# Seven block products for each tile pair of four feed-forwards, in four chunks, with the low parts of the inner tiles made on VectorE

**Profiler page.** How to read it: one execution, slowest core, us unless ns; L and a number is a source line. 1 busy time by engine, 2 the same in 40 slices (tenths; PEclk the granted TensorE clock), 3 DMA queues, 4 the chain that set the end, 5 groups by cost and what they waited for, 6 DMA issues and landing times. The chain is left out here.

```text
span 3583.7 us, 41702 instructions
## 1 busy us (share of the span) xinstructions
PE 3504.6 (98%) x15716; PEld 2778.8 (78%) x15740; DVE 1573.3 (44%) x2139; ACT 1285.5 (36%) x1802; POOL 443.9 (12%) x366
## 2 busy tenths in 40 slices
PE   9999999999999999999999999999999999999998
PEld 7787788877778886888876688887888886688886
DVE  3386433356643334333366733325333256733335
ACT  4243422234532224332343533225332333533324
POOL 0000111000211100221000022102221000022102
PEclk9999999999999999999999999999999999999999
DMA  4201233222022331333220233313333220133322
GB/s 146 88 1 30 82 94 103 103 71 77 30 82 94 101 104 59 96 97 110 81 72 18 65 96 97 116 57 97 97 96 107 82 84 18 53 95 99 111 71 77
DMA packets 78029, 292.06 MB, mean 81 GB/s; under 512 B 8656, under 2 KB 11472, under 8 KB 77648
## 3 DMA queue, kind: packets, MB, share of 16 engines
q1 hardware_dynamic: 77328, 289.31, 25.3%
q10 hardware_dynamic: 576, 1.05, 0.1%
HBM read 288.22 MB, written 2.10 MB: 81 GB/s over the span
## 5 line engine op out<-in xcount | busy, mean ns | idle before, releaser
L157 DVE TENSOR_TENSOR w_low<-w_raw,w_high 128x1024 fp32r<-128x1024 f32 (+4 forms) x513 | 672.5, 1311 | 1524.3 <-ACT w_high L152 1524.2
L191 PE MATMUL bank<-x_high,w_high 128*128 128x512 f32 x2856 | 1119.1, 392 | 18.8 <-DVE w_low L157 9.2
L193 PE MATMUL bank<-x_high,w_low 128*128 128x512 f32 x2856 | 1112.2, 389 | 0.0
L192 PE MATMUL bank<-x_low,w_high 128*128 128x512 f32 x2856 | 1111.9, 389 | 0.0
L152 ACT CAST w_high<-w_raw 128x1024 fp32r<-128x1024 f32 (+4 forms) x513 | 555.0, 1082 | 846.9 <-PE bank L193 838.9
L191 PEld LDWEIGHTS bank<-x_high,w_high 128*128 128x128 f32 x2856 | 536.5, 188 | 144.1 <-DVE w_low L157 14.0
L193 PEld LDWEIGHTS bank<-x_high,w_low 128*128 128x128 f32 x2856 | 536.3, 188 | 111.9
L192 PEld LDWEIGHTS bank<-x_low,w_high 128*128 128x128 f32 x2856 | 536.5, 188 | 111.3 <-issue 1.7
L191 PE MATMUL bank<-hidden_high,w_high 128*128 128x512 f32 x1056 | 410.8, 389 | 0.0
L192 PE MATMUL bank<-hidden_low,w_high 128*128 128x512 f32 x1056 | 410.8, 389 | 0.0
L193 PE MATMUL bank<-hidden_high,w_low 128*128 128x512 f32 x1056 | 410.8, 389 | 0.0
(11 more groups left out here) (543 smaller groups left out, 3473.5 us busy)
## 6 DMA issues: line engine op xcount, KB each, us to landing
w_raw<-in_stream SPq DMA_DIRECT2D x381, 512.0 KB, 3.5
w_raw<-in_stream SPq DMA_DIRECT2D x96, 704.0 KB, 4.0
w_raw<-in_stream SPq DMA_DIRECT2D x16, 384.0 KB, 3.1
w_raw<-in_stream SPq DMA_DIRECT2D x4, 576.0 KB, 3.7
dft_positions<-in_dft SPq DMA_DIRECT2D x2, 1024.0 KB, 4.7
w_raw<-in_stream SPq DMA_DIRECT2D x16, 128.0 KB, 2.0
out<-result SPq DMA_DIRECT2D x4, 512.0 KB, 2.7
h<-in_x ACTq DMA_DIRECT2D x4, 256.0 KB, 6.3
```

Source lines behind the costliest of these rows:

```text
L157: self.nc.vector.tensor_tensor(self.lo[:, j % 2, 0:size], self.raw[:, j % RAW_SLOTS, 0:size], self.hi[:, j % 2, 0:size].bitcast(F32), ALU. ...
L191: nc.tensor.matmul(out, lhs[0], rhs[0], start=start, stop=False)
L192: nc.tensor.matmul(out, lhs[0], rhs[1], start=False, stop=False)
L193: return nc.tensor.matmul(out, lhs[1], rhs[0], start=False, stop=stop)
```

**Timings so far.**

| | before |
|---|---|
| time, median of 3 runs | 3580.78 us (3578.96 to 3585.59) |
| the profiled execution: its own time, its span | 3585.51 us, 3583.7 us |
| mean granted clock of TensorE | 0.992 of full speed |
| TensorE matmul busy | 3504.6 us (98%), 15716 matmuls |
| TensorE weight load busy | 2778.8 us (78%) |
| VectorE busy | 1573.3 us (44%) |
| ScalarE busy | 1285.5 us (36%) |
| GpSimd busy | 443.9 us (12%) |
| DMA | 292.06 MB, mean 81 GB/s |

**Task.**

```python
def swiglu_2(x, w_gate, w_up, w_down):
    return (jax.nn.silu(x @ w_gate) * (x @ w_up)) @ w_down

for i in range(DEPTH):          # DEPTH is 2
    h = h + 0.5 * swiglu_2(rmsnorm(h, ffn1_norm[i]), ffn1_w_gate[i], ffn1_w_up[i], ffn1_w_down[i])
    ...
    h = h + 0.5 * swiglu_2(rmsnorm(h, ffn2_norm[i]), ffn2_w_gate[i], ffn2_w_up[i], ffn2_w_down[i])
    ...
```

**Change tried.** For the first two inner tiles a stage works as before (`CLASSIC`). For each of the other twenty, the gate tile and the up tile make a 2 by 2 block matrix with the two halves of the width, and the activations make another of the two halves of the width by the two halves of the tokens (256 each). The product is made of seven block products of 4 width tiles and 256 tokens instead of eight, with the Winograd form of Strassen's sums: four sums of weight blocks for each pair and four sums of activation blocks for each stage are made on VectorE, and partial results are copied out of the banks by ScalarE and added by VectorE. Each of the seven weight blocks (`unit`) is split into high and low parts, in six slots. The inner width is worked in chunks of 6, 6, 5 and 5 tiles; after each chunk its share of the down projection is added to the residual, so that 6 tiles of the hidden parts are kept in place of 22. The low part of a hidden tile is made on VectorE. The stage's loops are unrolled.

```diff
+HALF = T // 2
+CHUNKS = (6, 6, 5, 5)
+CLASSIC = 2
+UNITS = 6
 # TensorE
+                def product(f, kind, bank, high, low, start):
+                    u = unit_at(f, kind)
+                    pe.wait_ge(S.unit_low, 7 * strassen(f) + kind + 1)
+                    for q in range(HALF_T):
+                        whi, wlo = (w[:, u, q * P:(q + 1) * P] for w in (uhi, ulo))
...
+                        nc.tensor.matmul(bank, whi, high[:, q, :], start=first, stop=False, skip_group_check=True)
+                        nc.tensor.matmul(bank, whi, low[:, q, :], start=False, stop=False, skip_group_check=True)
+                        mm = nc.tensor.matmul(bank, wlo, high[:, q, :], start=False, stop=last, skip_group_check=True)
+                    mm.then_inc(S.used, 1)
+                def pair(f):
...
+                    product(f, 0, a, C.xhi[:, upper, left], C.xlo[:, upper, left], True)
+                    product(f, 1, e, C.xhi[:, lower, left], C.xlo[:, lower, left], True)
+                    pe.wait_ge(S.copied, 4 * g + 1)
+                    product(f, 2, a, thi[:, T2, :, :], tlo[:, T2, :, :], False)
+                    product(f, 3, b, thi[:, T1, :, :], tlo[:, T1, :, :], True)
+                    pe.wait_ge(S.copied, 4 * g + 2)
+                    product(f, 4, a, thi[:, T3, :, :], tlo[:, T3, :, :], False)
+                    pe.wait_ge(S.copied, 4 * g + 3)
+                    product(f, 5, b, C.xhi[:, lower, right], C.xlo[:, lower, right], False)
+                    pe.wait_ge(S.copied, 4 * g + 4)
+                    product(f, 6, a, thi[:, T4, :, :], tlo[:, T4, :, :], False)
...
+                for c, n in enumerate(CHUNKS):
+                    for f in range(max(CLASSIC, first_pair(c)), first_pair(c + 1)):
+                        pair(f)
+                    down(c, 0, range(0, n - 1))
+                    down(c, 1, range(0, 3))
+                    down(c, 0, range(n - 1, n))
+                    down(c, 1, range(3, n))
+                    for d in range(2, DT):
+                        down(c, d, range(n))
 # ScalarE, start of a stage
+                for t in range(DT):
+                    at = x_upper if t < HALF_T else x_lower
+                    nc.scalar.activation(at[:, t % HALF_T, :], C.h[:, t, :], ACT.Identity,
+                                         scale=norm(t)).then_inc(S.x_made, 1)
+                high(2, 2)
+                rstd_chain(nc, C, act, S, C.bank[summed or 6])
+                silu(0)
+                sums_high(T1)
+                sums_high(T3)
+                high(3, 3)
...
 # ScalarE, one pair
+                        if f > CLASSIC:
+                            act.wait_ge(S.added, 3 * strassen(f))
+                        copy_out(f, 1, bank[0], p1)
+                        if f > first_pair(c) and f > CLASSIC:
+                            silu(f - 1)
+                        unit(f, 6)
...
+                            act.wait_ge(S.used, 7 * strassen(f) + 2)
+                            unit(f + 1, 0)
+                        copy_out(f, 3, bank[0], u2)
+                        if not last:
+                            unit(f + 1, 1)
+                        copy_out(f, 4, bank[1], p5)
...
+                            unit(f + 1, 2)
+                        if f > CLASSIC:
+                            act.wait_ge(S.hid_ready, f)
+                        copy_out(f, 5, bank[0], u3)
+                        if not last:
+                            unit(f + 1, 3)
+                        if f > first_pair(c) and f > CLASSIC:
+                            hidden_high(f - 1)
+                        if not last:
+                            unit(f + 1, 4)
+                            unit(f + 1, 5)
 # GpSimd
-                    nc.gpsimd.tensor_tensor(hlo[:, at, :], hidden[:, u % 2:u % 2 + 1, :],
-                                            hhi[:, at, :].bitcast(F32), ALU.subtract).then_inc(S.hid_low, 1)
 # VectorE, start of a stage: the four sums of activations and their low parts (128x2048 each),
 # the sums and low parts of the first weight units; then one pair
+                        unit(f, 5)
+                        unit(f, 6)
+                        if not last:
+                            sum_one(f + 1)
...
+                        gate_left(f)
+                        if not last:
+                            sum_three(f + 1)
+                            unit(f + 1, 0)
+                        if f > first_pair(c) and f > CLASSIC:
+                            hidden_made(f - 1)
+                        if not last:
+                            sum_two(f + 1)
+                            unit(f + 1, 1)
+                            sum_four(f + 1)
+                            unit(f + 1, 2)
+                            unit(f + 1, 3)
...
+                        up_right(f)
+                        if not last:
+                            unit(f + 1, 4)
+                        gate_right(f)
+                        if f > first_pair(c) and f > CLASSIC:
+                            hidden_low(f - 1)
 # the stream: the same weights, in the order of the chunks
+def strassen_jobs(gate, up, down):
+    g, u = feature_jobs(gate), feature_jobs(up)
+    jobs = []
+    for c, n in enumerate(CHUNKS):
+        f = first_pair(c)
+        jobs += [j for pair in zip(g[f:f + n], u[f:f + n]) for j in pair]
+        jobs += feature_jobs(down[f * P:(f + n) * P])
+    return jobs
```

More of the change, by code:

```diff
@@ L893, in ffn_stage, with first_pair, down_job, rms_ffn_stage @@
     W.base += jobs
-def rms_ffn_stage(nc, C, scale, gain=None, summed=None, after=None, p_dram=None):
+def first_pair(chunk):
+    return sum(CHUNKS[:chunk])
+def down_job(chunk, d):
+    return 2 * first_pair(chunk + 1) + DT * chunk + d
+def rms_ffn_stage(nc, C, scale, norm, gain=None, summed=None, after=None, p_dram=None):
     W = C.W
-    up_jobs, down_jobs = 2 * FT, 2 * DT
-    jobs = up_jobs + down_jobs
+    jobs = 2 * FT + DT * len(CHUNKS)
     hidden, gated = C.ring[:, 0:2, :], C.ring[:, 2:4, :]
-    with ExitStack() as ctx:
-        hhi = ctx.enter_context(sbuf(nc, "hidden_high", [P, FT, T], F32R))
-        hlo = ctx.enter_context(sbuf(nc, "hidden_low", [P, FT, T], F32R))
+    left, right = slice(0, HALF), slice(HALF, T)
+    chunk_of = [c for c, n in enumerate(CHUNKS) for _ in range(n)]
+    base = W.base
+    def up_job(f, which):
+        return 2 * f + DT * chunk_of[f] + which
+    def strassen(f):
+        return f - CLASSIC
+    with ExitStack() as ctx:
+        def sb(name, shape, dtype=F32):
+            return ctx.enter_context(sbuf(nc, name, shape, dtype))
+        with sbuf(nc, "hidden_first", [P, 2 * CLASSIC, T], F32), sbuf(nc, "x_work", [P, DT, T], F32) as work:
+            pass
+        hid = sb("hidden_parts", [P, max(CHUNKS), 2, T], F32R)
+        hhi, hlo = hid[:, :, 0, :], hid[:, :, 1, :]
+        thi, tlo = (sb(n, [P, 4, HALF_T, HALF], F32R) for n in ("x_sums_high", "x_sums_low"))
+        uhi, ulo = (sb(n, [P, UNITS, HALF_T * P], F32R) for n in ("units_high", "units_low"))
+        s_one = sb("w_sum", [P, HALF_T * P])
+        part = sb("products", [P, 4, HALF])
+        p1, u2, p5, u3 = (part[:, i, :] for i in range(4))
+        x_upper, x_lower = work[:, 0:HALF_T, :], work[:, HALF_T:DT, :]
+        t_raw = [x_upper[:, :, left], x_upper[:, :, right], x_lower[:, :, right], x_lower[:, :, left]]
+        T1, T3, T2, T4 = range(4)
+        def raw(j):
+            return W.raw[:, (base + j) % RAW_SLOTS, :]
+        def arrived(eng, j):
+            eng.wait_ge(W.arrived[(base + j) % RAW_SLOTS], 16 * ((base + j) // RAW_SLOTS + 1))
+        def blocks(f):
+            g, u = raw(up_job(f, 0)), raw(up_job(f, 1))
+            n = HALF_T * P
+            return g[:, 0:n], g[:, n:2 * n], u[:, 0:n], u[:, n:2 * n]
+        def unit_raw(f, kind):
+            a11, a12, a21, a22 = blocks(f)
+            return (a11, a12, a11, s_one[:, :], a21, a12, a22)[kind]
+        def unit_at(f, kind):
+            return (7 * strassen(f) + kind) % UNITS
@@ L920, in _ @@
[L920 to L923, removed]
+                for j in range(jobs):
+                    if base + j + RAW_SLOTS >= len(W.sizes):
+                        break
+                    c = next(c for c in range(len(CHUNKS)) if j <= down_job(c, DT - 1))
+                    if j < 2 * CLASSIC:
+                        sp.wait_ge(S.low_ready, j + 1)
+                    elif j >= down_job(c, 0):
+                        sp.wait_ge(S.low_ready, 2 * CLASSIC + DT * c + j - down_job(c, 0) + 1)
+                    else:
+                        f, which = divmod(j - DT * c, 2)
+                        sp.wait_ge(S.unit_low, 7 * strassen(f) + 6 + which)
+                    size = W.sizes[base + j + RAW_SLOTS]
+                    sp.dma_start(raw(j)[:, 0:size], W.dram[base + j + RAW_SLOTS, :, 0:size]
+                                 ).then_inc(W.arrived[(base + j) % RAW_SLOTS], 16)
```

(129 more changed lines are left out.)

178 lines of the change are left out of this document (154 added, 24 removed).

**Effect.** Run time went up by 1.1%.

The changed kernel took 3616.92 us, median of 3 runs (3616.89 to 3622.31), against 3580.78 us: a ratio of 1.0108, 95% interval 1.0091 to 1.0125. It is slower by about 1%. The profiled execution has a span of 3615.1 us against 3583.7 us, 31.4 us longer; the medians lie 36.1 us apart, because the profiled execution of the kernel before was the longest of its three.

The account below looks back on a forecast made before the run. TensorE, busy without gaps, was taken to bound the four changed feed-forwards, with VectorE nearly as full. From 3581 us, 42 less for the pairs and 30 more for stage starts gave 3569 us, range 3535 to 3616.

Parts of the forecast that it names:

- TensorE's own saving: Four changed feed-forwards: 84 matmuls of 256 columns take 10.08 us a pair instead of 10.88, at most 64 us less.
- ring of VectorE and ScalarE in the middle pairs: Middle pairs: gate, silu, weight unit, thirteen VectorE operations to next gate, about 10.5 us; 10.35 on average, 42 us less.
- start of each stage: Stage starts: VectorE's activation sums and their low parts, 17.6 us, leave TensorE standing 6 to 9 us, 30 in all.
- chunk changes: Between chunks of inner tiles: covered by 5 us of down work and costing little.
- The other side: Ring takes 11 us in every middle pair, copies behind weight casts; about 3616 us; slower by over 0.2%, chance 0.31.

**Why the prediction was wrong.**

The forecast was 3569 us, faster; the kernel took 3616.92 us. TensorE's own saving was right: a pair needs 84 matmuls of 0.12 us, 10.08 us, in place of 10.88 us, 64 us less in all. Against that 94 us of waits came, where the forecast had 52. The three terms of the forecast are laid below against the second of the four changed feed-forward stages, taken four times:

| waits of TensorE, us in four stages | forecast | measured |
|---|---|---|
| ring of VectorE and ScalarE in the middle pairs | 22 | 32 |
| start of each stage | 30 | 34 |
| chunk changes, in the down projections | "little" | 28 |

**The main cause** of the slower kernel is that VectorE, now busy nearly all of a pair, is held up by GpSimd operations that run beside its own. In each middle pair (neither first nor last of its chunk) VectorE stands 1.1 us while GpSimd multiplies the gate, its round is 10.91 us instead of 9.8 us, and TensorE needs 10.08 us. With that multiply cut to 8 columns the kernel took 3574.49 us, 0.9988 of the kernel before, where the change as made is at 1.0108. Moving one more operation to GpSimd made it worse, 1.0195.

**The ring of the middle pairs** was put at "about 10.5 us": 9.5 us of VectorE's own work and about 1 us of waits between the engines, which would come out at 22 us over TensorE's own time. The work was about right (10.91 less 1.1 is 9.8 us), and the waits were not there: with the hold-up gone the round fitted into TensorE's 10.08 us, with VectorE idle for a moment. What was missing was the hold-up: the forecast charged each VectorE operation its length alone and never laid GpSimd's operation beside it. It cost 8.1 us a stage, 32 us in all, so that a wrong account came near the right size.

**Chunk changes** were said to be "covered by 5 us of down work and cost little". This step failed by most: the down projections take 126.8 us a stage instead of 119.9, 28 us in all. With two banks for eight tiles, TensorE's third job waits for the residual of the first, and VectorE made the next weight's low part before it, behind ScalarE's cast. With only that order turned the kernel took 3589.98 us, 1.0039 of before, 25 us less than the change as made. In the last chunk GpSimd's adds of squares lengthened the same chain: cut to 8 columns, they let a low part take 0.82 us in place of 1.45 us and a down phase 28.8 us in place of 31.1.

**The start of each stage** was put at 6 to 9 us, 30 us in all; it was 8.5 us in the second stage, 34 in all. The size was nearly right and the account was not. The sums of activations have 1,024 elements, 1.2 us each, not the 2,048 of the forecast and of the comment in the diff. VectorE still came late, and TensorE then stood 4.2 us, because ScalarE's first copy of a product stood behind the cast of a tile whose gate GpSimd was still multiplying: that multiply lasted 5.7 us beside a busy VectorE, and still 4.7 us when cut to 8 columns. With the cast moved one pair later 2 us a stage came back on average, and 2.5 to 2.8 us of wait stood at the last product of the pair instead (1.2 us in the first stage).

**The other side** of the forecast, slower with 11 us in every middle pair and about 3616 us, came to the microsecond, and that was luck. Its 11 us were to come from copies standing behind weight casts on ScalarE; the round of 10.91 us is VectorE's, and without GpSimd's multiply ScalarE's line was short enough. Against TensorE's 10.08 us it charged 44 us for the middle pairs, which cost 32, and 40 us for the starts, which cost 34; the 15 us that it allowed for chunk changes were 28.

With four edits together (the multiply and the adds cut to 8 columns, the second tile's parts one pair later, the residual before the low part) the kernel took 3536.05 us, 0.9887 of before. In the second stage 6 us over TensorE's own account stayed, 4.4 us of them at its start; in the other three the first four pairs took 42.1 us where they took 44.0 there. That was not tried further. How the gate could be scaled by the row factor with no GpSimd operation and no more VectorE time was not tried either: this run leaves that work and the adds of squares out, so 3536 us is a bound for a kernel that has yet to be found, and of the four edits only the two on order keep all work.

**What to carry to other kernels.**

When a change fills VectorE to within 10% of the engine that bounds, add up more than its own operations: in these runs a GpSimd operation that read SBUF beside two-input VectorE operations added nearly its own length to VectorE's line, or was starved itself. So work moved to GpSimd to relieve a full VectorE can cost more than it frees (31 us here for 0.6 us of work a pair). And where a loop is cut into chunks, walk through the first three jobs of each chunk: what runs in the shadow of a long loop is exposed at every new start, and putting the operation whose inputs are ready ahead of one that must wait for another engine gave back 25 us.

**What the runs showed of the hardware.**

The hold-up goes both ways and isn't shared out evenly. A VectorE operation of 0.42 us took 1.52 us beside a GpSimd operation of 1.71 us; a GpSimd operation of 1.29 us took 5.72 us while VectorE ran two-input operations without a gap, and none of those was longer than usual. How much GpSimd has to do hardly matters when it is the one that stands: an operation of 8 columns, 0.35 us elsewhere, took 4.67 us in the same place. What decides which of the two stands is left open by these runs.

TensorE's clock fell at the start of the second of the four feed-forward stages. Behind the stand of 4.2 us, 24 matmuls of 256 columns came 0.213 us apart in place of 0.12, and the windows give a granted clock of 0.50 there, which is 1.2 GHz in place of 2.4 (length, busy us and counts, clock):

```profile
2085.00:2089.40 4.40, 0.21 (x2) 0.01 (x1) 2.49 (x5) 0.89 (x3) 2.68 (x1) 0.81 0.01 4
2089.40:2094.50 5.10, 5.05 (x23) 5.05 (x24) 5.00 (x9) 1.93 (x4) 0.00 (x0) 0.50 0.58 198
```

That cost 24 x 0.093 = 2.2 us, half of what the wait itself cost. The length of a wait doesn't tell whether the clock falls behind it. With the second tile's parts one pair later it stayed at its upper level behind a wait of 2.8 us in the second stage, and fell behind one of 2.5 us in the third. With all four edits it fell behind a wait of 1.7 us in the second stage. With the multiply cut alone it stayed up behind a wait of 3.2 us in the fourth. The windows right behind the last three of these waits, in this order:

```profile
2535.00:2541.00 6.00, 6.00 (x39) 6.00 (x40) 4.63 (x10) 3.36 (x7) 0.47 (x1) 0.73 0.10 14
2068.60:2073.00 4.40, 4.39 (x25) 4.39 (x26) 4.37 (x9) 2.13 (x4) 0.00 (x0) 0.64 0.00 0
3159.70:3164.70 5.00, 4.92 (x41) 4.92 (x42) 4.89 (x9) 2.68 (x7) 0.00 (x0) 1.00 0.55 186
```

So a part of what an edit at a stage's start seems to give or cost can be these slow matmuls, 1.3 to 2.3 us a stage in the changed kernel.
